# Load order of a bias tile and VectorE's order at the entry of a neighbourhood attention stage

### What is the reference?

```python
def hyena_mixer(z, ...):                       # z = (h @ w_in)[..., :1536]
    z = zp[:, :-2] * short_w[0] + zp[:, 1:-1] * short_w[1] + zp[:, 2:] * short_w[2] + short_b
    v, x1, x2 = jnp.split(z, 3, axis=-1)
    y = x1 * long_conv(v, filt[:, 0], skip[0])
    y = x2 * long_conv(y, filt[:, 1], skip[1])
...
def neighborhood_attention(q, k, v, k_ctx, v_ctx, rpb):
        s_loc = jnp.einsum('bhjqd,bhrjkd->bhjqrk', q_r, k_r) * scale + bias
        s_loc = jnp.where(col_ok[:, :, None, :], s_loc, NEG_INF_2)
        s_ctx = jnp.einsum('bhjqd,bhcd->bhjqc', q_r, k_ctx) * scale
        p = jax.nn.softmax(jnp.concatenate([s_loc, s_ctx], axis=-1), axis=-1)
...
x = x + gt1 * (jnp.concatenate([y_hy, y_na], axis=-1) @ w_mix_out[i])
```

### What was edited?

The first bias tile moves from the third to the first place of its group in the list of loads, ahead of both Fourier tables. VectorE copies groups 0, 2 and 4 of the turned hyena rows ahead of the bias addition and maximum of job 0. Nothing is added or removed.

```diff
-        loads += [("fu", 0), ("gm", 0), ("bias", 0), ("bias", 1), ("out4", 0), ("out4", 1)]
+        loads += [("bias", 0), ("fu", 0), ("gm", 0), ("bias", 1), ("out4", 0), ("out4", 1)]
...
+    put_hz(p, p.dve, "D")
     dve_max(p, p.na, 0)
-    put_hz(p, p.dve, "D")
     dve_over(p, p.na, 0)
```

### Where does the old version spend its time?

How to read it: one execution, slowest core, us unless ns; L and a number is a source line. 1 busy time by engine, 2 the same in 40 slices (tenths; PEclk the granted TensorE clock), 3 DMA queues, 4 the chain that set the end, 5 groups by cost and what they waited for, 6 DMA issues and landing times.

```text
span 2464.8 us, 27274 instructions
## 1 busy us (share of the span) xinstructions
PE 2351.5 (95%) x10889; PEld 1767.8 (72%) x10891; DVE 1808.4 (73%) x2030; ACT 1225.1 (50%) x1438; POOL 412.0 (17%) x445
## 2 busy tenths in 40 slices
PE   6987999999999999899999989999999999999998
PEld 2465797544589878454997568878877888788786
DVE  4855687685689855465665268888888898889897
ACT  1142553223155321233443267677767777777775
POOL 1244470133148010262220000000000000000000
PEclk9988999996999999899999999999999999999999
DMA  8641568542447874205565349989998999899995
GB/s 329 237 169 62 217 262 312 216 177 77 163 178 262 318 306 183 85 35 202 208 240 187 135 182 357 359 323 359 357 349 330 371 347 371 316 368 348 369 344 221
DMA packets 49464, 630.36 MB, mean 256 GB/s; under 512 B 7456, under 2 KB 8049, under 8 KB 11633
## 3 DMA queue, kind: packets, MB, share of 16 engines
q1 hardware_dynamic: 44192, 618.81, 66.4%
q10 hardware_dynamic: 2752, 6.99, 0.8%
q0 software_dynamic: 2384, 2.73, 0.3%
HBM read 624.83 MB, written 3.67 MB: 255 GB/s over the span
## 4 chain that ended last, share of the span: by engine, by line
PE 81%; DVE 10%; DMA 3%; ACT 3%; issue 2%; POOL 0%; ACTq 0%; SPq 0%; DVEq 0%
PE psum L1175 18%; PE psum L1176 18%; PE psum L1177 18%; PE psum L1043 5%; PE psum L1070 4%; PE psum L2515 3%; DVE sbuf L724 2%; DVE ring_r L1170 2%; PE psum L1259 2%; DMA ring<-in_t_moe 1%; PE psum L1210 1%; PE psum L2518 1%; PE psum L3131 1%; PE psum L2188 1%; PE psum L1233 1%
## 5 line engine op out<-in xcount | busy, mean ns | idle before, releaser
L1176 PE MATMUL psum<-ring_r,sc_r 128*128 128x512 f32 x1688 | 665.7, 394 | 0.0
L1170 DVE TENSOR_TENSOR ring_r<-ring,sbuf_r 128x2048 fp32r<-128x2048 f32 (+1 forms) x287 | 540.5, 1890 | 145.8 <-ACT sbuf_r L1161 144.0
L1161 ACT CAST sbuf_r<-ring 128x2048 fp32r<-128x2048 f32 (+1 forms) x287 | 445.0, 1556 | 327.6 <-PE psum L1177 245.1
L1170 DVE TENSOR_TENSOR ring_r<-ring,sc_r 128x2048 fp32r<-128x2048 f32 (+1 forms) x243 | 475.9, 1970 | 111.6 <-ACT sc_r L1161 111.0
L1161 ACT CAST sc_r<-ring 128x2048 fp32r<-128x2048 f32 (+1 forms) x243 | 397.6, 1643 | 248.6 <-PE psum L1177 217.2
L1175 PE MATMUL psum<-sbuf_r,sc_r 128*128 128x512 f32 (+1 forms) x1148 | 426.7, 372 | 5.0 <-DVE sc L2842 3.5
L1176 PEld LDWEIGHTS psum<-ring_r,sc_r 128*128 128x128 f32 x1688 | 317.3, 188 | 72.1 <-issue 1.4
L724 DVE SCALAR_TENSOR_TENSOR sbuf<-ring,sbuf 128x512 f32<-128x512 f32 x405 | 332.2, 827 | 15.7 <-DMA ring<-in_t_ada 10.2
L1177 PE MATMUL psum<-sbuf_r,sc_r 128*128 128x512 f32 x860 | 340.1, 395 | 0.0
L1175 PE MATMUL psum<-sc_r 128*128 128x512 f32 x828 | 331.0, 400 | 0.0
L1177 PE MATMUL psum<-sc_r 128*128 128x512 f32 x828 | 324.2, 392 | 0.0
(11 more groups left out here) (357 smaller groups left out, 2838.2 us busy)
## 6 DMA issues: line engine op xcount, KB each, us to landing
ring<-in_t_moe SPq DMA_DIRECT2D x168, 2048.0 KB, 8.0
ring<-in_t_ada SPq DMA_DIRECT2D x48, 2048.0 KB, 8.8
ring<-in_t_mlp SPq DMA_DIRECT2D x32, 2048.0 KB, 8.1
ring<-in_t_win SPq DMA_DIRECT2D x17, 2048.0 KB, 9.2
ring<-in_t_ffn SPq DMA_DIRECT2D x16, 2048.0 KB, 8.0
ring<-in_t_out SPq DMA_DIRECT2D x7, 2048.0 KB, 8.2
ring<-in_t_bias SPq DMA_DIRECT2D x2, 2048.0 KB, 11.1
spectra<-sc POOLq DMA_DIRECT2D x5, 512.0 KB, 4.6
```

Source lines behind the costliest of these rows:

```text
L1161: p.act.e.copy(p.r(hi), src).then_inc(*p.sig("high", st.tag, n))
L1170: p.dve.e.tensor_tensor(p.r(src), src, p.r(hi), ALU.subtract).then_inc(*p.sig("lowp", st.tag, n))
L1176: e.matmul(out, l[0], r[1], start=False, stop=False)
```

### How fast was the old version?

| what | us |
|---|---|
| median of 3 runs | 2462.89 |
| lowest, highest | 2457.36, 2465.97 |
| the profiled execution | 2466.12 |
| its span in the profile | 2464.8 |
| TensorE busy in the span | 2351.5 (95%) |
| VectorE busy | 1808.4 (73%) |
| ScalarE busy | 1225.1 (50%) |
| GpSimd busy | 412.0 (17%) |
| idle of VectorE that the first bias tile ended | 8.9, once |

### What happened to the run time?

The edit hardly moved the run time (-0.22%).

The changed kernel took 2454.98 us, median of 9 runs (2451.6 to 2457.23), against 2459.04 us for the kernel before in 9 runs (2456.87 to 2465.97). The ratio, taken over all the runs of both, is 0.9978 with a 95% interval of 0.9969 to 0.9987: faster by 0.22%, or 5.4 us. The two medians alone lie 4.1 us apart, which the interval (3.2 to 7.6 us) holds. The span of the profiled execution went from 2464.8 to 2455.9 us.

The account below looks back on a forecast made before the run. TensorE carries most of the kernel, but at the change a transfer bounds the chain of waits. The 4.7 us direct gain plus likeliest 1 to 2 from the clock gave about 6 us: 2457 us, 2451 to 2463.5 8 times in 10.

Parts of the forecast that it names:

- The direct term: At the entry of neighbourhood attention: ScalarE's first exponential starts near 1014.6 us against 1019.27, 4.7 us earlier.
- two waits: Ahead of the first exponential: VectorE's 8.94 us for the bias tile and TensorE's 4.15 us before its last four transposes.
- The clock: TensorE's granted clock, 0.57 from 1030 to 1040 us: with fewer stops 0 to 5 us may come back, likeliest 1 to 2.
- The rival fear: Low clock moves to some 10 us of fully busy work, costing about 5 us more, ending near 2465; no separate chance.
- the pace of twenty transposes in a row: TensorE before its stop: twenty took 2.40 us, so the last four should take about 0.5 us.
- Where it reaches: Behind the first exponential: all 32 jobs hang on this one, so the 4.7 us should reach the end.
- the earlier output tiles: Output tiles are loaded earlier, but TensorE shows no wait for them, so nothing was counted.

### Why was the prediction right?

**The cause.** The stage of neighbourhood attention began with a transfer on its critical path. The first bias tile was issued at 1005.47 us and landed 8.85 us later, while its score was ready, VectorE stood idle for 8.94 us and its copy of the turned hyena rows was queued behind it. With the tile issued ahead of the Fourier tables, at 976.61 us, the first exponential starts 4.83 us earlier, measured in both profiles from the same mark, the issue of the first load of this group. The stage, counted from this mark to the first matmul of the output projection, is 6.35 us shorter, so this is the larger part. With the load order changed alone the first exponential came exactly as early, and the kernel took 0.9979 of the time before (0.9969 to 0.9989), against 0.9978 (0.9969 to 0.9987) for the whole change. That is the main cause, and it is shown. The other 1.52 us lie behind the first exponential, where less time was spent at the low clock.

**The direct term.** Forecast: ScalarE's exponential 4.7 us earlier, because the last four transposes follow the others at once and ScalarE's last copy and its gap of 1.3 us come right behind. Measured: 4.83 us. The 24 transposes took 2.84 us in one go, the copy started at 1011.59, the gap of 1.32 us behind it is a table load of 1.28 us. The maximum was ready earlier than ScalarE, as forecast. The Trainium skill, "ScalarE: Activation LUTs", section "What ACT_TABLE_LOAD costs", puts a load at 1283 ns, and this case's 1.28 us agrees; it adds a drain of about 1380 ns, and here the exponential starts 0.02 us behind the end of the load, so no such drain shows.

**What the forecast did not separate.** It said that the change takes two waits away, that of the first job's maximum for the tile and that of TensorE for a copy. Both hang on one transfer, and each part of the change removes the second wait by itself. The new order on VectorE alone brought the exponential forward by 3.66 us, since it takes the copies out from behind the transfer; on top of the new load order it brought nothing (36.88 us from the mark with and without it). The direct term was right, but for it half of the edit is idle.

**The clock.** Forecast: 0 to 5 us, likeliest 1 to 2. Measured: 1.52 us behind the first exponential, with the time at the 1.2 GHz level there down from 15.6 to 10.3 us. Another 5.0 us at that level lay ahead of the exponential in the kernel before, where TensorE worked in only 2.18 us, and are gone. The rival fear, that the low clock moves to a busier stretch, came true in part: the first convolution step took 5.71 us instead of 4.45. But from its start to the start of the second step it was 16.10 us instead of 16.46, and the second step took 3.60 us instead of 4.75; these 0.36 and 1.15 us are the gain. That the long stop matters to the clock is shown by filling it in the kernel before with idle transposes: the four transposes behind it took 0.66 us instead of 1.12, and the stretch behind the exponential became 2.70 us shorter, but the exponential itself moved by only 0.42 us. The forecast set those 1.12 us against the pace of twenty transposes in a row and read them as over twice as slow; against four at the full clock it is 1.7 times. The Trainium skill, "TensorE: Matmul & The Clock Gate", section "HAM oscillation — how this bites in real kernels", tells of waits for transfers that send TensorE back to its cold level, and this case's 4.15 us stop of TensorE, for a copy queued behind the transfer and with slow transposes after it, agrees. The same section prices time at the cold level at half of itself, which as an estimate gives 2.7 us for the 5.3 us less behind the first exponential; the profiles show 1.52 us there.

**Where it reaches.** Forecast: all of it gets to the end of the stage, nothing for the earlier output tiles. Measured: the output projection starts 147.96 us behind the mark instead of 154.31, which is 6.35 us against the 6 us forecast. Its first matmul waited 0.39 us for a ScalarE copy in both kernels and for no tile, so that the first output tile brought nothing by being issued at 1059.31 us instead of 1096.20, as forecast. These 6.35 us are those of one profile each; with the load order changed alone, with the same exponential, they were 7.19.

**The time.** 2457 us was forecast, 2451 to 2463.5 us as range; 2454.98 us was measured. That the two lie only 2 us apart is in part luck. The forecast started from 2462.89 us, the median of three runs, and with six more runs that median fell to 2459.04 us, 3.9 us less; and the medians of the two kernels differ by 4.1 us, where the forecast took off 6. The two errors partly cancel. The ratio over all the runs is the better judge of the gain, and its 5.4 us (3.2 to 7.6 us by the interval) agree with the forecast 6 us. Faster by over 0.3% had a chance of 0.33 and within 0.3% one of 0.63; it came out at 0.22%.

### What carries over to other kernels?

Where loads go out from one list through a ring, look at each stage's first use of a tile and sort the list by first use: here the tile used at the stage's entry stood behind two that were used later, and moving it cost nothing: no wait for a Fourier table shows in the stage. Where a queue of one engine holds work that needs a transfer ahead of work that doesn't, either an earlier load or a changed order helps, and the second of the two brings little: here the order added nothing to the earlier load, and the earlier load added 1.17 us to the order. Try them one at a time. For a change of a few us in a long kernel, measure from marks next to it: in the six profiles of this case the unchanged stretch ahead of the mark varied by 4.7 us (973.25 to 977.92) and that behind the stage by 3.7 us (1329.27 to 1332.93), as much as the effect.

### What did the runs show of the hardware that was not expected?

TensorE's clock fell to the 1.2 GHz level behind stops of only about 1 us as well. In the changed kernel the longest stop between the transposes and the first convolution step was 0.96 us, and the clock was at that level for 6.9 of the 8 us from 1014 to 1022. With both of the stops of about 0.9 us filled by idle transposes the fall came later, from 1023 on.

The stops alone did not fix how long the low clock lasted. The changed kernel and the one with the load order alone have the same two stops, of 0.87 and 0.96 us, at the same distances from the mark, yet one profile shows 10.3 us at the lower level and the other 6.9. So it is not shown that filling the stops, which also left 6.9 us, shortened that time.

Less time at the lower level went with a shorter stretch behind the first exponential, at much the same rate in all six profiles, one for each kernel (us):

| kernel | at 1.2 GHz | first exponential to output projection |
|---|---|---|
| before | 15.6 | 112.60 |
| changed | 10.3 | 111.08 |
| load order alone | 6.9 | 110.24 |
| VectorE's order alone | 6.9 | 109.76 |
| before, long stop filled | 6.8 | 109.90 |
| changed, two short stops filled | 6.9 | 109.66 |

Against the kernel before, each us less at the lower level came with 0.27 to 0.34 us less in this stretch. The four kernels with 6.8 or 6.9 us still differ by 0.58 us, so a gain below that is not to be read from one profile.
